# An expert layer's slot table: one-hot products against a table scattered to DRAM

**Trace summary.** The page is one execution under the profiler, slowest core; times in us unless marked ns, Lnnn a source line. Parts: engine busy times, 40 slices in busy tenths (PEclk is TensorE's granted clock), DMA queues, the critical chain, the costliest instruction groups (busy, mean ns, idle before and its releaser), DMA issues.

```text
span 1437.3 us, 19925 instructions
## 1 busy us (share of the span) xinstructions
PE 1411.2 (98%) x7406; PEld 1196.5 (83%) x7406; DVE 1164.5 (81%) x1018; ACT 993.0 (69%) x950; POOL 47.3 (3%) x47
## 2 busy tenths in 40 slices
PE   9998999999998999999999999999999999999997
PEld 8887999988886788888888888888888888888885
DVE  6967554547967788988988898888889889989887
ACT  7666434336775677877777777787787777778775
POOL 2000000000000000000000000000000000000000
PEclk9999999999999999999999999999999999999999
DMA  9553555355435799999999999999999999999993
GB/s 355 205 176 118 175 177 186 123 182 193 140 97 180 276 371 386 350 387 388 381 373 388 387 362 388 387 360 387 388 367 381 388 387 361 388 387 361 387 388 147
DMA packets 216519, 438.46 MB, mean 305 GB/s; under 512 B 8384, under 2 KB 14672, under 8 KB 216464
## 3 DMA queue, kind: packets, MB, share of 16 engines
q1 hardware_dynamic: 212272, 423.42, 81.8%
q0 software_dynamic: 3904, 14.21, 3.3%
q10 hardware_dynamic: 288, 0.08, 0.0%
HBM read 429.30 MB, written 8.39 MB: 305 GB/s over the span
## 4 chain that ended last, share of the span: by engine, by line
PE 90%; DVE 5%; ACT 3%; issue 1%; DMA 0%; ACTq 0%; DVEq 0%
PE ps L1506 87%; PE ps L1918 2%; DVE w_lo L920 1%; ACT w_hi L532 1%; DVE xn L945 0%; PE ps L1901 0%; DVE xdt L942 0%; PE ps L1526 0%; DVE xbc L945 0%; DVE raw L942 0%; DVE w_lo L942 0%; DMA gains<-p_gains_dram 0%; ACT xn L560 0%; ACT hT_hi L579 0%; ACT w_hi L551 0%
## 5 line engine op out<-in xcount | busy, mean ns | idle before, releaser
L942 DVE TENSOR_TENSOR w_lo<-stage,w_hi 128x2048 fp32r<-128x2048 f32 (+1 forms) x340 | 766.3, 2270 | 104.8 <-ACT w_hi L551 99.9
L551 ACT ACTIVATE w_hi<-stage 128x2048 fp32r<-128x2048 f32 x336 | 644.7, 1919 | 176.2 <-PE ps L1506 170.5
L1506 PE MATMUL ps<-w_hi,hT_hi 128*128 128x512 f32 (+1 forms) x1088 | 428.4, 394 | 3.1 <-DVE hT_lo L942 2.3
L1506 PE MATMUL ps<-w_hi,hT_lo 128*128 128x512 f32 (+1 forms) x1088 | 421.2, 387 | 0.0
L1506 PE MATMUL ps<-w_lo,hT_hi 128*128 128x512 f32 (+1 forms) x1088 | 420.4, 386 | 0.0
L1506 PEld LDWEIGHTS ps<-w_hi,hT_hi 128*128 128x128 f32 x1088 | 204.8, 188 | 45.0 <-issue 5.2
L1506 PEld LDWEIGHTS ps<-w_hi,hT_lo 128*128 128x128 f32 x1088 | 204.6, 188 | 42.5
L1506 PEld LDWEIGHTS ps<-w_lo,hT_hi 128*128 128x128 f32 x1088 | 205.0, 188 | 38.7
L920 DVE TENSOR_TENSOR w_lo<-stage,w_hi 128x2048 fp32r<-128x2048 f32 (+4 forms) x72 | 146.6, 2041 | 97.0 <-ACT w_hi L532 96.8
L1506 PE MATMUL ps<-w_hi,hid_hi 128*128 128x512 f32 x536 | 210.3, 392 | 0.0
L1506 PE MATMUL ps<-w_hi,hid_lo 128*128 128x512 f32 x536 | 208.7, 389 | 0.0
(11 more groups left out here) (247 smaller groups left out, 825.5 us busy)
## 6 DMA issues: line engine op xcount, KB each, us to landing
stage<-e_gate_dram SPq DMA_DIRECT2D x112, 1024.0 KB, 8.2
stage<-e_up_dram SPq DMA_DIRECT2D x112, 1024.0 KB, 8.5
stage<-e_down_dram SPq DMA_DIRECT2D x112, 1024.0 KB, 8.1
stage<-w_in_dram SPq DMA_DIRECT2D x20, 1024.0 KB, 7.1
stage<-w_gate_dram SPq DMA_DIRECT2D x10, 1024.0 KB, 5.1
stage<-w_up_dram SPq DMA_DIRECT2D x10, 1024.0 KB, 5.1
stage<-w_down_dram SPq DMA_DIRECT2D x10, 1024.0 KB, 4.8
stage<-w_out_dram SPq DMA_DIRECT2D x8, 1024.0 KB, 5.0
```

Of the source, the lines that this page charges most:

```text
L551: return nc.scalar.activation(out, in_, ACT.Copy)
L942: return nc.vector.tensor_tensor(out, a_, b_, op)
L1506: return nc.tensor.matmul(out, lhsT, rhs, start=start, stop=stop, skip_group_check=True)
```

**Starting point.**

| what | value |
| --- | --- |
| time, median of 3 runs (lowest to highest) | 1438.23 us (1437.62 to 1438.45) |
| time of the profiled execution | 1439.17 us |
| its span | 1437.3 us |
| busy: TensorE / VectorE / ScalarE / GpSimd | 1411.2 / 1164.5 / 993.0 / 47.3 us |
| from 527 to 646 us (about one expert): TensorE / VectorE / ScalarE busy | 119.00 / 106.86 / 91.40 of 119.00 us |
| DRAM traffic there | 374 GB/s |
| mean granted TensorE clock | 0.996 of full speed |
| one-hot comparison (`pick`) | 16 instructions, median 0.282 us |
| gather of the rows, issue to landing, median | 8.9 us |
| TensorE's weight load at 488.39 us | idle 0.46 us before it, for `w_lo` |

**Reference program.**

```python
def moe_swiglu(h, router_w, e_gate, e_up, e_down):
    b, s, d = h.shape
    t = h.reshape(b * s, d)
    logits = (t @ router_w).astype(jnp.float32)
    top_val, top_idx = lax.top_k(logits, TOP_K)
    gates = jax.nn.softmax(top_val, axis=-1)
    combine = jnp.sum(jax.nn.one_hot(top_idx, N_EXPERTS, dtype=jnp.float32) * gates[..., None], axis=1)
    out = jnp.zeros_like(t)
    for e in range(N_EXPERTS):
        y = swiglu(t, e_gate[e], e_up[e], e_down[e])
        out = out + combine[:, e:e + 1].astype(t.dtype) * y
    return out.reshape(b, s, d)

def reference(...):
    for layer in range(DEPTH):
        h = rmsnorm(x, attn_norm[layer])
        ...
        x = x + mix @ w_out[layer]
        h = rmsnorm(x, ffn_norm[layer])
        if layer % 2 == 0:
            x = x + swiglu(h, w_gate[i], w_up[i], w_down[i])
        else:
            x = x + moe_swiglu(h, router_w[i], e_gate[i], e_up[i], e_down[i])
    return rmsnorm(x, final_norm)
```

**Modification.** The token's row id, norm scale, flag and the gate weight of each of its two choices form an entry of four numbers. After expert 0's setup VectorE makes the 512 entries and their places (`entries`), and four indirect transfers of GpSimd write them into a DRAM table that was cleared earlier. For each later expert in the loop GpSimd loads the 128 entries of its slots when `to_ready` has been signalled, and VectorE waits for that load at the unit "up 3, half 1", where before it took the product's result at "gate 3, half 1". The comparison and the two products are left for expert 0 (slots and rows), the comparison also for expert 7 (results). Apart from this, the first transposes of x for layer 1 stand one product of three matmuls earlier among the dense layer's last ones.

```diff
@@ -260,7 +260,7 @@
...
         tok = sb("tok", [P, TB, 3 + NE], F32, ffn)
-        info = sb("info", [P, 3 + NE], F32, ffn)
+        info = sb("info", [P, 4], F32, ffn)
         slot_r = sb("slot_r", [P, 1], F32, ffn)
@@ -272,6 +272,11 @@
...
         fgain = sb("fgain", [P, D], F32, ffn)
+        blank = sb("blank", [P, NE * S * 4 // P], F32, ffn)
+        entry = sb("entry", [P, TB, 2, 4], F32, ffn)
+        entry_at = sb("entry_at", [P, TB, 2], F32, ffn)
+        entry_row = sb("entry_row", [P, TB, 2], U32, ffn)
+        entry_pos = sb("entry_pos", [P, TB, 2, NE], F32, ffn)
         ffn_row = pick.rearrange("p b t -> p (b t)")
@@ -290,6 +295,7 @@
...
         acc = nc.dram_tensor("acc_rows", (S + P, D), F32, kind="Internal").ap()
+        table = nc.dram_tensor("slot_table", (NE * S, 4), F32, kind="Internal").ap()
...
@@ -470,11 +476,17 @@
...
             pool.dma_start(x_rows.rearrange("(b p) d -> p b d", p=P), x[:]).then_inc(s["rows_out"], 16)
+            nc.gpsimd.memset(blank[:], 0.0).then_inc(s["blank_ready"], 1)
+            pool.wait_ge(s["blank_ready"], 1)
+            pool.dma_start(table.rearrange("(p r) w -> p (r w)", p=P), blank[:]).then_inc(s["table_blank"], 16)
             pool.dma_start(fgain[:], a["final_norm"].rearrange("(o d) -> o d", o=1).to_broadcast([P, D])) \
...
-            def gather(q):
-
+            def gather(q, n):
+
+                e = q - n * NE + 1
+                pool.wait_ge(s["to_ready"], q + (1 - n))
+                pool.dma_start(info[:, 0:4], table[e * S + n * P:e * S + n * P + P, :]).then_inc(s["info_in"], 16)
                 pool.wait_ge(s["from_ready"], q + 2)
@@ -502,8 +514,15 @@
...
                 nc.gpsimd.memset(flag[:], 0.0).then_inc(s["scatter_free"], 1)
+                if n == 0:
+                    pool.wait_ge(s["entry_ready"], 1)
+                    pool.wait_ge(s["table_blank"], 16)
+                    for tb, r in product(range(TB), range(2)):
+                        pool.indirect_dma_start(table, bass.IndirectOffsetOnAxis(entry_row[:, tb, r:r + 1], 0),
+                                                entry[:, tb, r, :], None).then_inc(s["table_in"], 16)
+                    pool.wait_ge(s["table_in"], 16 * 2 * TB)
                 for e in range(NE - 1):
-                    gather(e + q0)
+                    gather(e + q0, n)
                     scatter(e + q0, n)
@@ -1363,28 +1382,41 @@
...
                     last = nc.vector.tensor_scalar(pick[:, tb, :], iota[:, first:first + P],
-                                                   place[:, tb, bass.ds(e, 1)], None, ALU.is_equal)
+                                                   place[:, tb, e:e + 1], None, ALU.is_equal)
                 last.then_inc(s["picked"], 1)
-            def slots_from(q, n, first):
-
-                dve.wait_ge(s["slot_known"], q + 1)
-                if not first:
-                    dve.wait_ge(s["slot_known_r"], q)
-                    dve.wait_ge(s["to_ready"], q - n)
-                link(nc.vector.tensor_copy(info[:], ps[:, 3, 0:3 + NE]))
+            def slots_first(n):
+
+                dve.wait_ge(s["slot_known"], n + 1)
+                link(nc.vector.tensor_copy(info[:], ps[:, 3, 0:4]))
                 nc.vector.tensor_copy(from_row[:], info[:, 0:1]).then_inc(s["from_ready"], 1)
+
+            def slots_from(q, n):
+
+                dve.wait_ge(s["info_in"], (q - n) * 16)
+                nc.vector.tensor_copy(from_row[:], info[:, 0:1]).then_inc(s["from_ready"], 1)
+
+            def entries():
+
+                link(tt(entry_pos[:], chosen, place.rearrange("p b (r e) -> p b r e", r=1)
+                        .to_broadcast([P, TB, 2, NE]), ALU.mult))
+                for r, gate in enumerate((gate0, gate1)):
+                    nc.vector.tensor_copy(entry[:, :, r, 0:3], tok[:, :, 0:3])
+                    nc.vector.tensor_copy(entry[:, :, r, 3:4], gate.rearrange("p (b o) -> p b o", o=1))
+                link(nc.vector.reduce_sum(entry_at[:], entry_pos[:], axis=AX.X))
+                link(stt(entry_at[:], top_i[:, :, 0:2], float(S), entry_at[:], ALU.mult, ALU.add))
+                nc.vector.tensor_copy(entry_row[:], entry_at[:]).then_inc(s["entry_ready"], 1)
...
-            def slots_to(e, q):
+            def slots_to(q):
...
                 dve.wait_ge(s["y_hi_done"], q * 2 + 2)
-                nc.vector.tensor_copy(slot_w[:], info[:, bass.ds(e + 3, 1)])
+                nc.vector.tensor_copy(slot_w[:], info[:, 3:4])
                 link(stt(slot_to[:], info[:, 2:3], -1.0, spare_id, ALU.mult, ALU.mult))
@@ -1411,7 +1443,7 @@
...
-            def expert(e, q, n, first, last):
+            def expert(q, n, first, last):
@@ -1433,12 +1465,12 @@
...
                             .then_inc(s["pick_t_read"], 1)
-                    if (kind, t, half) == ("gate", 2, 0) and not last:
-                        choose(e + 1, first)
+                    if (kind, t, half) == ("up", 0, 1) and last:
+                        choose(NE - 1, first)
                     if (kind, t, half) == ("gate", 3, 0) and not last:
-                        slots_to(e, q)
-                    if (kind, t, half) == ("gate", 3, 1) and not last:
-                        slots_from(q + 1, n, False)
+                        slots_to(q)
+                    if (kind, t, half) == ("up", 3, 1) and not last:
+                        slots_from(q + 1, n)
                     if (kind, t, half) == ("down", ET - 2, 1) and not last:
@@ -1453,16 +1485,18 @@
...
                 split(q0, NSP)
-                slots_from(q0, n, True)
+                slots_first(n)
                 slots_scale(q0)
                 split(q0, NSP + 1)
+                if n == 0:
+                    entries()
                 start = links[0]
                 with dve.Fori(0, NE - 1) as e:
-                    link_base[0], links[0] = e * 2, start
-                    expert(e, e + q0, n, first, False)
-                    assert links[0] == start + 2
-                link_base[0], links[0] = 0, start + 2 * (NE - 1)
-                expert(NE - 1, q0 + NE - 1, n, first, True)
+                    link_base[0], links[0] = e, start
+                    expert(e + q0, n, first, False)
+                    assert links[0] == start + 1
+                link_base[0], links[0] = 0, start + NE - 1
+                expert(q0 + NE - 1, n, first, True)
@@ -1771,7 +1805,7 @@
...
                                              (1, 0, 1), (1, 1, 1), (1, 0, 0), (1, 1, 0)):
-                                if (n, tb, i) == (1, 1, 0):
+                                if (n, tb, i) == (1, 0, 0):
                                     transpose_x(2, 0, IN_ROWS)
@@ -1885,7 +1919,7 @@
...
-                pe.wait_ge(s["picked"], q0 + 1)
+                pe.wait_ge(s["picked"], 2 * (q0 // NE) + 1)
                 for k in range(KC):
@@ -1903,11 +1937,10 @@
...
-            def know_slots(q):
-
-                pe.wait_ge(s["picked"], q + 1)
+            def know_slots():
+
                 for tb in range(TB):
-                    last = mm(ps[:, 3, 0:3 + NE], pick[:, tb, :], tok[:, tb, :], tb == 0, tb == 1)
+                    last = mm(ps[:, 3, 0:4], pick[:, tb, :], tok[:, tb, 0:4], tb == 0, tb == 1)
                 last.then_inc(s["slot_known"], 1)
@@ -1961,13 +1994,12 @@
...
                     if (kind, t, half) == ("gate", 1, 0) and last:
+                        pe.wait_ge(s["picked"], 2 * n + 2)
                         for tb in range(TB):
...
                         turn(q, t - 1)
-                    if (kind, t, half) == ("gate", 3, 0) and not last:
-                        know_slots(q + 1)
                     if (kind, t, half) == ("down", ET - 2, 0) and not last:
@@ -1988,7 +2020,7 @@
...
                 pe.wait_ge(s["tok_ready"], 1)
-                know_slots(q0)
+                know_slots()
                 up_or_gate(q0, 1)
```

More of the change, by code:

```diff
@@ L308, in trunk @@
             logit_t_read logit_done gap_ready gap_exp pos_done mask_ready warm_ready onehot_zero picked rows_out acc_out
-            rows_back row_in slot_known slot_known_r tok_ready from_ready to_ready scattered scatter_free acc_back pick_t_done
+            rows_back row_in blank_ready table_blank table_in entry_ready info_in slot_known slot_known_r tok_ready from_ready to_ready scattered scatter_free acc_back pick_t_done
             pick_t_read gath gath_hi gath_ready comb_done acc_done more_ready final final_second gained""".split()
```

**Predicted.** The prediction took TensorE to bound the expert layer. Slot products, `entries` stall and transposes summed to -3.1 + 1.2 + 0.3 = -1.6 us, giving 1436.6 us, with a range of 1434.2 to 1441.0.

**Outcome.** The edit hardly moved the run time (+0.32%).

The changed kernel takes 1442.20 us, median of 9 executions (1439.39 to 1444.68), against 1437.54 us (1436.70 to 1438.94) for the kernel before, measured beside it. The ratio is 1.0032, 95% interval 1.0020 to 1.0044: 4.7 us slower. The changed kernel's nine times span 5.3 us, the nine of before 2.2 us. The profiled execution took 1439.58 us.

What follows compares the result with a forecast made beforehand.

Steps and rivals of the forecast that it cites:

- the comparisons that VectorE loses are off the path: Expert layer: VectorE's removed comparisons, 0.56 us an expert, were claimed not to move the end, as TensorE bounds it.
- The slot product: Expert layer: each of seven products removed from TensorE's stream was claimed to cost 0.44 us, 3.1 us in all.
- 1.2 us of stall: Expert 0's start: some eight added VectorE instructions, about 1.5 us, were claimed to stall 1.2 us, once.
- The table load: Expert loop: GpSimd's load was expected to land in 7 to 8 us, with 8.9 us left, so no stall.
- The rival that I named: Expert loop: load lands after 11 us, TensorE loses over 1 us in each of seven experts, about 1444 us; slower: 0.23.
- The transposes: Turn to layer 1: moving x's transposes three matmuls sooner makes TensorE wait and x's third part later, 0.3 us lost.

**Why the prediction was wrong.**

The forecast was 1436.6 us, 1.6 us faster; the changed kernel takes 1442.2 us, 4.7 us slower than the kernel before. **The main cause is one comparison.** For the last expert the change makes the one-hot matrix at "up 0, half 1" of that expert, behind the split of weights that VectorE makes at that unit, and TensorE transposes it at once after that unit. That split waits for ScalarE's copy, which waits for TensorE to end the unit, as there are three split buffers. So TensorE waits for its own last result to go through ScalarE and VectorE: 5.08 us in the trace. With this comparison alone moved ahead of expert 7 the kernel took 1434.8 us in place of 1442.2; the kernel before with only a late comparison added took 1445.3 us in place of 1437.4. In the traces the stretch around that wait is 6.9 us shorter in the first pair and 7.3 us longer in the second.

**The step that failed: "the comparisons that VectorE loses are off the path".** That holds for the comparisons removed from the loop. But the one that was left had moved, and the sum put it at nothing without a reason. Before, it was made at "gate 2, half 0" of expert 6, some 95 us before TensorE used it (1223.5 and 1318.3 us). It cost 5.1 us of wait and, with the clock, 6.9 us. The diff shows the new place, and the durations in the trace of before were enough to price it: after TensorE has ended a unit, ScalarE's copy takes 1.9 us, VectorE's split 2.3 and the comparison 0.5, with handovers about 5 us.

**Not in the sum at all: the clock.** During the wait the granted clock fell from 2.4 to 1.2 GHz, and products started 0.43 us apart in place of 0.23 until about 4 us after work had resumed. From the transposes of the one-hot matrix to the next transposes, 24 products later, it took 7.56 us (1316.96 to 1324.52), and 5.75 us (1313.54 to 1319.29) where the comparison was early: 1.8 us. The Trainium skill, "TensorE: Matmul & The Clock Gate", section "What's actually happening", says that "the default state is throttled, and activity releases the throttle"; the trace agrees, with a granted clock of 0.79 and 0.76 in the two windows at the wait and 1.00 on either side. Its section "Wait — 56ns, not 53.3ns?" gives 426.7 ns from start to start at 512 columns at the low clock, and the trace has 427 (six intervals in 2.56 us from 1317.88); for the full clock it gives 215.7 ns, and the products here keep 227; the measurement decides.

**The slot product, 0.44 us each: right, a little small.** An expert became 0.50 us shorter (118.93 to 118.43 us), 3.5 us in seven against 3.1 foretold. With the last comparison made ahead of expert 7 and the transposes put back, the table alone made the kernel 3.7 us faster (1433.7 against 1437.4, ratio 0.9975, 0.9965 to 0.9985).

**`entries` (VectorE's work of making the table's entries), 1.2 us of stall: wrong, it cost nothing.** I took TensorE's 0.46 us wait at that place to mean that VectorE was busy. It had been idle itself for 1.51 us just before, behind ScalarE, which was loading a function table, and the eight instructions (1.1 us) went into that gap.

**The table load in 7 to 8 us, no stall: the conclusion right, the number too high.** It landed in 4.9 to 5.1 us in all seven experts and was wanted 7.9 us after its issue. I had raised the 5.5 us of a 64 KB load for heavier traffic, calling the traffic around it light. That was a misreading: from 31 to 41 us, when it was under way, the kernel before moved 374 GB/s, as much as in the expert layer, so there was no ground to go above 5.5. The rival that I named, a landing of 11 us, did not come near.

**The transposes, 0.3 us lost: right in kind, half the measured size.** Full clock gives 0.58 us (6.90 to 7.48 us for the stretch), since the product that they pushed back also feeds VectorE's third part of x, and behind that part, in VectorE's order, stand the low parts for which layer 1's first product waits. A second pair of traces gives 0.58 us as well. The medians of two pairs of kernels give 0.8 and 1.0 us, but neither is clear of the noise.

The sum by the first trace (products, transposes, wait, clock): -3.5 + 0.6 + 5.1 + 1.8 = +4.0 us, measured +4.7 (interval 2.9 to 6.3). The two profiled spans, 1437.3 and 1437.8 us, don't show this: that execution of the kernel before was 2.5 us later at the dense layer's first 64-row product (324.74 against 322.28; 0.8 us are there at 47 us, behind a start in which TensorE's first transposes of x began at 5.53 us against 5.13 and took 3.67 us against 2.72; the rest comes with a granted clock of 0.98 against 1.00 from 13 to 100 us), and its gather of expert 0's rows by one-hot products took 5.00 us, at a lower clock, against 3.81. That is 3.7 us that have nothing to do with the change.

**What to carry to other kernels.**

When a diff takes work out of a loop, look for the last turn that can't do without it, and price its new place first: one step on the critical path of one unit ate seven savings. An item that TensorE needs must stand, in VectorE's program order, ahead of any work that waits for TensorE to end the unit before it; otherwise the wait is a whole round trip, here 5.1 us, and the fallen clock adds a third to it. Compare stretches of two traces at the same instruction, and not the spans of two single executions.

**What the runs showed of the hardware that was not expected.**

- The clock falls during short waits too: after 2.88 us of idle TensorE it was low for the next six products. In one trace (the comparison made right behind `hid`, two us sooner) it also fell at the turn of the layers, where the same transposes took 1.97 us in place of 1.31 (granted clock 0.87 from 320 to 333 us), though TensorE's idle time there was as in the other traces (0.76 us). What decides it in one execution and not in another stays open.
- Nine executions of the changed kernel differ by up to 5.3 us, with mean granted clocks from 0.993 to 0.997. With the transposes put back in it, the profiled execution was 4.7 us longer than the changed kernel's, with granted clocks of 0.96 from 13 to 100 us and 0.89 from 466 to 482 us, where the other has 1.00; 0.65 us of the difference stood already at 47 us.
- A GpSimd load of 2 KB lands in 4.9 us at 381 GB/s in all, not much less than the 5.5 us of a 64 KB load at about the same traffic (374 GB/s from 31 to 41 us). The Trainium skill, "DMA: Bandwidth & Descriptors", section "Anatomy of one DMA — SWDGE (gpsimd) path", puts the fixed part at about 2.0 us; what is measured here, issue included, is more than twice that.
